# First weight columns split before the norm's spread, and five unread matmuls in TensorE's early waits

**Profiler page.** How to read it: one execution, slowest core, us unless ns; L and a number is a source line. 1 busy time by engine, 2 the same in 40 slices (tenths; PEclk the granted TensorE clock), 3 DMA queues, 4 the chain that set the end, 5 groups by cost and what they waited for, 6 DMA issues and landing times.

```text
span 957.3 us, 14052 instructions
## 1 busy us (share of the span) xinstructions
PE 931.4 (97%) x5304; PEld 795.4 (83%) x5304; DVE 610.1 (64%) x1037; ACT 497.3 (52%) x866; POOL 31.1 (3%) x43
## 2 busy tenths in 40 slices
PE   5999999999999999889999999999999999999998
PEld 5899989889989899667888888888877788888886
DVE  4787867767575687867645554546787664555443
ACT  4477541365465575656544444534675754444431
POOL 1001000000000001200000000001000000000000
PEclk9999989999999999999999999999999999999999
DMA  9353322255444555412566555654444256655550
GB/s 324 135 176 102 136 62 89 93 184 196 166 133 134 168 167 187 132 45 90 179 196 194 176 176 181 199 188 149 165 128 137 89 183 194 194 175 176 182 191 23
DMA packets 106294, 148.24 MB, mean 155 GB/s; under 512 B 12564, under 2 KB 59344, under 8 KB 106112
## 3 DMA queue, kind: packets, MB, share of 16 engines
q1 hardware_dynamic: 102014, 145.34, 47.1%
q0 software_dynamic: 704, 1.77, 0.5%
q10 hardware_dynamic: 3522, 0.39, 0.3%
HBM read 146.03 MB, written 1.45 MB: 154 GB/s over the span
## 4 chain that ended last, share of the span: by engine, by line
PE 88%; DVE 7%; ACT 3%; issue 1%; DMA 1%; SPq 0%; DVEq 0%; ACTq 0%
PE ps L1862 25%; PE ps L1864 24%; PE ps L1863 24%; PE ps L1957 4%; DVE wlo L1149 3%; ACT whi L636 1%; PE ps L2081 1%; PE ps L1997 1%; PE ps L2087 1%; PE ps L2235 1%; DMA C<-in_consts 1%; DVE G L1314 0%; PE ps L2443 0%; PE ps L2474 0%; PE ps L2039 0%
## 5 line engine op out<-in xcount | busy, mean ns | idle before, releaser
L1149 DVE TENSOR_TENSOR wlo<-raw,whi 128x1024 fp32r<-128x1024 f32 (+1 forms) x272 | 321.5, 1223 | 217.0 <-ACT whi L636 216.7
L636 ACT ACTIVATE whi<-raw 128x1024 fp32r<-128x1024 f32 (+1 forms) x272 | 271.3, 1045 | 274.3 <-PE ps L1864 273.6
L1862 PE MATMUL ps<-whi,xh 128*128 128x512 f32 (+1 forms) x544 | 217.4, 400 | 0.9 <-DVE wlo L1149 0.5
L1864 PE MATMUL ps<-whi,xl 128*128 128x512 f32 (+1 forms) x544 | 211.8, 389 | 0.0
L1863 PE MATMUL ps<-wlo,xh 128*128 128x512 f32 (+1 forms) x544 | 211.5, 389 | 0.0
L1862 PEld LDWEIGHTS ps<-whi,xh 128*128 128x128 f32 x544 | 102.2, 188 | 22.4 <-issue 2.6
L1864 PEld LDWEIGHTS ps<-whi,xl 128*128 128x128 f32 x544 | 102.1, 188 | 21.3
L1863 PEld LDWEIGHTS ps<-wlo,xh 128*128 128x128 f32 x544 | 102.4, 188 | 18.6
L1862 PE MATMUL ps<-xh,whi 128*128 128x256 f32 x384 | 112.9, 294 | 3.3 <-DVE xl L1215 3.0
L1863 PE MATMUL ps<-xl,whi 128*128 128x256 f32 x384 | 110.2, 287 | 0.0
L1864 PE MATMUL ps<-xh,wlo 128*128 128x256 f32 x384 | 110.1, 287 | 0.0
(11 more groups left out here) (391 smaller groups left out, 1191.3 us busy)
## 6 DMA issues: line engine op xcount, KB each, us to landing
raw<-in_l_w_gate SPq DMA_DIRECT2D x44, 512.0 KB, 3.9
raw<-in_l_w_up SPq DMA_DIRECT2D x44, 512.0 KB, 4.9
raw<-in_l_w_down SPq DMA_DIRECT2D x44, 512.0 KB, 4.6
raw<-in_l_w_in SPq DMA_DIRECT2D x36, 512.0 KB, 4.5
raw<-in_a_w_in SPq DMA_DIRECT2D x32, 512.0 KB, 4.7
raw<-in_w_kv SPq DMA_DIRECT2D x16, 512.0 KB, 4.7
raw<-in_b_w_in SPq DMA_DIRECT2D x16, 512.0 KB, 4.3
raw<-in_l_w_o SPq DMA_DIRECT2D x16, 512.0 KB, 4.4
```

Of the source, the lines that this page charges most:

```text
L636: nc.scalar.activation(whi[:, g % HIGH, a], raw[:, g % RAW, a], ACT.Copy).then_inc(hi_done, 1)
L1149: nc.vector.tensor_tensor(wlo[:, g % LOW, a], raw[:, g % RAW, a], whi[:, g % HIGH, a].bitcast(F32), ALU.subtract).then_inc(lo_done, 1)
L1862: mm(o_, a_h, b_h, start=start, stop=False, skip_group_check=True)
L1864: return mm(o_, a_l, b_h, start=False, stop=stop, skip_group_check=True)
```

**Timings so far.**

- median of 3 runs: 959.14 us (958.78 to 959.14)
- span of the profiled execution: 957.3 us
- TensorE matmul busy: 931.4 us (97%)
- VectorE busy: 610.1 us (64%)
- ScalarE busy: 497.3 us (52%)
- chain that ended last, by engine: PE 88%, DVE 7%, ACT 3%, issue 1%, DMA 1%

**Reference program.**

```python
def rms_norm(x, g):
    xf = x.astype(jnp.float32)
    y = xf * lax.rsqrt(jnp.mean(xf * xf, axis=-1, keepdims=True) + EPS)
    return (y * g.astype(jnp.float32)).astype(x.dtype)

def gated_deltanet_mixer(hn, w_in, conv_w, a_log, dt_bias, out_norm_g, w_out):
    proj = hn @ w_in                       # (256 x 1024) @ (1024 x 4112)
    qkv = causal_conv_silu(proj[..., :A_CONV_CH], conv_w)
    ...

x = x + gated_deltanet_mixer(rms_norm(x, a_norm_g[i]), a_w_in[i], ...)
```

**Modification.** ScalarE makes the first half unit's high part in two pieces of 512 columns of the buffer (the row block k = 0, then k = 1); the first has a semaphore of its own. VectorE makes the low part of the first piece ahead of the copy of the spread norm, and that of the second after `low` of k = 0. `fm` for k = 0 of the first projection waits for the first piece alone. VectorE also fills `rbc` with ones at its start; TensorE multiplies these three times (128 x 128 by 512 columns) ahead of everything else, and the identity twice after the norm's spread, into PSUM bank 2, where nobody reads the result.

```diff
@@ ScalarE, first_norm
-                hi(0, parts=(0,))
+                act.wait_ge(S("first_half"), 16)
+                nc.scalar.activation(whi[:, 0, 0:512], raw[:, 0, 0:512], ACT.Copy).then_inc(S("first_hi"), 1)
+                nc.scalar.activation(whi[:, 0, 512:1024], raw[:, 0, 512:1024], ACT.Copy).then_inc(hi_done, 1)
                 high(range(2))
@@ VectorE, first_norm
+                nc.vector.memset(rbc[:], 1.0).then_inc(S("warm"), 1)
                 dve.wait_ge(*past("na", "ss", NT))
...
                 nc.vector.tensor_copy(cols[:, 0, 0:N_ROWS0], ps[:, 0, 0:N_ROWS0]).then_inc(S("cols_done"), 1)
+                dve.wait_ge(S("first_hi"), 1)
+                nc.vector.tensor_tensor(wlo[:, 0, 0:512], raw[:, 0, 0:512], whi[:, 0, 0:512].bitcast(F32), ALU.subtract)\
+                    .then_inc(S("first_lo"), 1)
                 spread("na")
                 dve.wait_ge(S("cols_done"), 1)
                 scaled(range(2))
-                lo(0, parts=(0,))
-                low(range(2))
+                low((0,))
+                dve.wait_ge(hi_done, 1)
+                nc.vector.tensor_tensor(wlo[:, 0, 512:1024], raw[:, 0, 512:1024], whi[:, 0, 512:1024].bitcast(F32), ALU.subtract)\
+                    .then_inc(lo_done, 1)
+                low((1,))
                 scaled(range(2, 4))
                 lo(0, parts=(1,))
@@ TensorE, fm
-                    pe.wait_ge(lo_done, 2 * (g + apart * half) + 1 if i is None else i * 8 + (2 * (g + apart * half) + 1))
+                    if first and not half:
+                        pe.wait_ge(S("first_lo"), 1)
+                    else:
+                        pe.wait_ge(lo_done, 2 * (g + apart * half) + 1 if i is None else i * 8 + (2 * (g + apart * half) + 1))
...
+                        if first and k == 1:
+                            pe.wait_ge(lo_done, 1)
@@ TensorE, start
+            def warm(a, b):
+
+                mm(ps[:, 2, :], a, b, start=True, stop=True)
+
+            pe.wait_ge(S("warm"), 1)
+            for _ in range(3):
+                warm(rbc[:, 0:P], rbc[:].unsqueeze(1).to_broadcast([P, 2, T]))
             pe.wait_ge(S("const_in"), 32)
...
             spread("na")
+            for _ in range(2):
+                warm(ident, ident.unsqueeze(1).to_broadcast([P, 4, P]))
             pe.wait_ge(S("cols_done"), 1)
...
-                fm(U_QKV + 2 * p, J_QKV + p, xh, xl, each="na" if p == 0 else None,
+                fm(U_QKV + 2 * p, J_QKV + p, xh, xl, each="na" if p == 0 else None, first=p == 0,
```

More of the change, by code:

```diff
@@ L1923, in tm_rows, with fm @@
                         after(n)
-            def fm(g, j, h_, l_, i=None, free=True, each=None, between=None, inside=None, after=None, apart=1):
+            def fm(g, j, h_, l_, i=None, free=True, each=None, between=None, inside=None, after=None, apart=1, first=False):
                 if free:
```

**Estimate beforehand.** TensorE, busy 97% of the span, was taken as the bound. Gains of 1.1, 2.2 and 0.4 us sum to 3.7, capped near 3.5 and taken as 3.3 after convolution losses: 955.8 us, range 954.8 to 958.4.

**After the run.** Change in run time: -0.53%.

| | before | after |
|---|---|---|
| median | 959.03 us (958.71 to 959.42, 6 runs) | 953.32 us (952.83 to 957.23, 6 runs) |
| ratio, with 95% interval | | 0.9947 [0.9935, 0.9959] |
| span of the profiled execution | 957.3 us | 951.6 us |
| TensorE matmul busy | 931.4 us | 931.9 us |

The changed kernel is faster by 5.7 us in the medians and by 5.7 us in the two profiled spans. By the ratio the gain is 5.1 us, 3.9 to 6.2; the ratios here differ a little from the quotients of the medians.

The account below looks back on a forecast made before the run.

Parts of the forecast that it names:

- That the first product starts 1.1 us earlier, near 12.2, by the early split: Start of TensorE's first projection: VectorE splits the first 512 columns while waiting, so the first product starts about 1.1 us earlier.
- That the 24 products take 2.9 us instead of 5.1: First 24 products of the first projection: at the high clock, if unread matmuls keep TensorE busy, another 2.2 us gained.
- That VectorE's second half unit of weights caps the gain at 3.5 us by ending near 15.3: Before the eight transposes: they need this half unit, so move at most 3.3 us; with their own 0.4, near 3.5.
- That a few tenths are lost at the convolution: Where the convolution's chain waits on ScalarE: a few tenths of the gain may be lost, so 3.3 us was taken.
- That the gain is the head start, which lasts to the end unless something takes it back: Whole span: with TensorE busy 97%, the first projection's head start should last unless VectorE or a load takes it back.
- That a low clock could hold the two last unread matmuls until 15.1 and cost 1.8 us: Behind the spread: two 512-column products take up to 4.7 us, delaying the first product; about 961.0 us, chance of slower 0.06.

**Why the prediction was too small.**

The main cause of the gain is TensorE's clock, raised before the real work by matmuls that nobody reads. With the five unread matmuls alone the kernel took 953.84 us against 958.87 before; with the early split alone it took 958.08. The whole change took 953.32 and, measured again, 953.76.

**That the first product starts 1.1 us earlier, near 12.2, by the early split.** Near in size: it started at 12.05 instead of 13.34, 1.29 us earlier. Alone, the early split moved it by 1.02 us and the unread matmuls by 0.70, so part of the 1.29 came from a cause that this step did not count.

**That the 24 products take 2.9 us instead of 5.1.** Right: they ran from 12.05 to 14.99, 2.94 us. The two parts of the change overlap: in single traces, at the start of the fifth row block of the first projection (k = 4), the split alone gave a lead of 2.2 us, the unread matmuls alone 3.4, both together 4.0.

**That VectorE's second half unit of weights caps the gain at 3.5 us by ending near 15.3.** This cap did not bind. The half unit ended at 13.54 + 1.21 = 14.75, and the transposes that need it began at 14.99, straight behind the last product. The sum was wrong as well: transposes 3.3 us earlier and 0.4 us shorter make 3.7, so the cap took nothing off. The half unit ended before 15.3 in part because two things had been counted at the old pace. The norm's spread ran at the high clock, 0.71 us instead of 1.18; and the raw weights were there by 8.55 instead of 9.05, so VectorE's early piece was done at 10.14, not 10.35. The spread norm was thus copied from 10.06, where 10.39 had been taken. That the weights came earlier looks like luck: their arrival differs between the traces, and ScalarE waited for them until 9.05 in the kernel before, 8.87 with the split alone and 8.53 without the last two unread matmuls. The transposes started 3.6 us earlier and took 1.03 us instead of 1.43. The lead is 4.0 us, where 3.3 had been taken.

**That a few tenths are lost at the convolution.** They were not: the lead is still 3.96 us at the load of the diagonal blocks, near 115 us.

**That the gain is the head start, which lasts to the end unless something takes it back.** This is the step that failed. The clock was priced only where the change puts matmuls; what it does further on, 0.86 from 60 to 72 us and 0.76 from 120 to 134 in the kernel before, was put at nothing without a reason. In the changed kernel's trace the clock from 120 to 134 us was 0.88, 3.4 us less at half speed, and the lead grew from 3.96 us ahead of it to 5.80 behind it; a second trace of the same kernel, on another chip, went from 4.10 to 5.72. Across the kernel before and these and four other traces, each microsecond more or less at half clock in the two stretches moved the lead by 0.35 to 0.53 us. In the profiled execution a head start of 4.0 us and 1.8 us from the later clock give the 5.8 us at 183 us, against 5.7 at the end. With the head start of 4.0 alone the time would have been about 955 us, inside the range. For the median the shares are not shown: at a mean clock of 0.996 the gain was 5.4 us, at 0.993 it was 2.5, and one execution of the changed kernel, with 0.991, took 957.23 us.

**That a low clock could hold the two last unread matmuls until 15.1 and cost 1.8 us.** It did not come about: they took 1.88 us, and even with the first three taken out 1.96 us in the one trace of that kernel.

What stays open is how the work of the first microseconds acts on the clock 60 and 120 us later, and whether it does so in every execution. In the traces the lead and the time at half clock go together; the mechanism is not shown.

**What to carry to other kernels.**

If the first matmuls of a kernel start at twice their later distance while TensorE idles for loads, unread matmuls in that wait can be worth more than a shorter chain to the first product: here 5.0 us against 0.8, each alone. Put them into the last wait too; in the one trace without them there, a wait of 2.13 us was followed by a granted clock of 0.57. Read the granted clock over the whole span before calling anything downstream unchanged. One profile holds one draw of it, so compare several executions by their mean clock, but within one kernel: the mean leaves out a low clock at the start. Where an early gain seems to run into another engine, work out again what that engine itself waits for: here its half unit ended at 14.75 us, not 15.3, and held up nothing.

**What the runs showed of the hardware.**

In the kernel before all 24 first products went 0.21 us apart; with the early split alone 15 did, then 0.12. The Trainium skill, "TensorE: Matmul & The Clock Gate", Part 1, says that the throttled state is the default and that activity releases it, and that the count of slow matmuls at the start differs from run to run. The starts of these traces agree with the first: with the five unread matmuls ahead, all 24 went 0.12 us apart. The counts of 24 and 15 belong to two kernels; no run here shows how the count of one kernel differs.

The clock fell to half between 60 and 72 us in six of the seven traces with TensorE shown busy for 12.00 of 12.00 us, and again between 120 and 134 us in five of the seven. These falls came under load, and activity alone does not account for them. How long an execution runs at half differs from one to the next: the kernel without the three products of ones took 951.38 us in the execution with a granted clock of 1.00 in both stretches, and 956.36 to 956.38 us in three with a mean clock of 0.992 to 0.993.
